# A seven-product down projection for the first chunk of the feed-forward block, with GpSimd making part of the operand sums

### What does this kernel compute?

```python
def swiglu(x, w_gate, w_up, w_down):
    return (jax.nn.silu(x @ w_gate) * (x @ w_up)) @ w_down
...
for i in range(DEPTH):
    h = rms_norm(x, g_mix[i])
    y = mixer(i, h)            # convolution in layer 0, attention in layer 1
    x = x + y
    x = x + swiglu(rms_norm(x, g_ffn[i]), w_gate[i], w_up[i], w_down[i])
```

### Which lines change?

The chunks become 8, 6 and 8 planes. In the first chunk, of both layers, the down projection is done in quads too: two output planes and a pair of column tiles, seven products of half the depth (4 planes) each, 12 quads in all. Each product is added to X by VectorE as it ends, and later products of a quad go on accumulating in the same PSUM bank. The sums of hidden planes overwrite HS: VectorE makes those of the first pair, GpSimd those of the second and third. HS is therefore saved to DRAM beforehand and loaded back afterwards by SyncE's queue. GpSimd makes the sums of the down weights in WS. The hidden planes and down weights change from bf16 to fp16.

```diff
-FF_GROUPS = [list(range(0, 6)), list(range(6, 14)), list(range(14, 22))]
+FF_GROUPS = [list(range(0, 8)), list(range(8, 14)), list(range(14, 22))]
...
+DOWN_QUADS = [(mp, p) for p in range(NPR) for mp in range(NCH // 2)]
+DOWN_FIRST = [("u1", 0), ("v1", 0), ("w", 0), ("u1", 1), ("u2", 0), ("v1", 1), ("v2", 0), ("u3", 0),
+              ("u2", 1), ("w", 1), ("u4", 0), ("v2", 1), ("u3", 1)]
+DOWN_LATER = [("u1", 0), ("v1", 0), ("u4", -1), ("u2", 0), ("w", 0), ("v2", 0), ("u3", 0)]
+
+
+def down_order():
+
+    out = [(what,) + DOWN_QUADS[n] for what, n in DOWN_FIRST]
+    for n in range(2, len(DOWN_QUADS)):
+        out += [(what,) + DOWN_QUADS[n + back] for what, back in DOWN_LATER]
+    return out + [("u4",) + DOWN_QUADS[-1]]
...
+    HSD = nc.dram_tensor("HSD", [2, NPR, 128, 12 * 374], F16, kind="Internal").ap()
...
+            def tile_sum_ready(gi, p, what):
+
+                pe.wait_ge(*at("hsum", l, p, what))
+                if gi and what != 3:
+                    pe.wait_ge(*at("hback%d" % p, l, max(g for g in SEVEN if g < gi)))
...
+                sums, hs = WS[:, down_set(gi, mp), mp % 2], HS[l, p]
+                half = len(FF_GROUPS[gi]) // 2
+                low, high, made = slice(0, half), slice(half, 2 * half), "dsum_v" if p == 0 else "dsum_p"
+                first = what in ("w", "u1", "v1")
...
+                if what == "u1":
+                    pe.wait_ge(*at("prod", l, filled(gi, 0, False), p))
+                    lhs, rhs = w1[:, low], SF[:, low, a0:a1]
+                elif what == "w":
+                    pe.wait_ge(*at("prod", l, filled(gi, 1, False), p))
+                    lhs, rhs = w1[:, high], SF[:, high, a0:a1]
+                elif what == "v1":
+                    pe.wait_ge(*at(made, l, gi, p, 1))
+                    pe.wait_ge(*at("dwsum", l, gi, mp, 1))
+                    lhs, rhs = sums[:, 0], hs[:, 0]
+                elif what == "u2":
+                    pe.wait_ge(*at("down_part", *key, "u1"))
+                    pe.wait_ge(*at(made, l, gi, p, 2))
+                    pe.wait_ge(*at("dwsum", l, gi, mp, 2))
+                    lhs, rhs = sums[:, 1], hs[:, 1]
+                elif what == "v2":
+                    pe.wait_ge(*at("down_part", *key, "v1"))
+                    pe.wait_ge(*at("dwsum", l, gi, mp, 4))
+                    pe.wait_ge(*at("prod", l, filled(gi, 1, True), p + NPR))
+                    lhs, rhs = sums[:, 2], SF[:, high, b0:b1]
+                elif what == "u3":
+                    pe.wait_ge(*at("down_part", *key, "u2"))
+                    pe.wait_ge(*at(made, l, gi, p, 3))
+                    pe.wait_ge(*at("dwsum", l, gi, mp, 3))
+                    lhs, rhs = w2[:, low], SF[:, low, b0:b1]
+                else:
+                    pe.wait_ge(*at("down_part", *key, "u3"))
+                    pe.wait_ge(*at(made, l, gi, p, 4))
+                    lhs, rhs = w2[:, high], hs[:, 2]
+                for k in range(half):
+                    mm = e.matmul(ps[:, b, 0:n], lhsT=lhs[:, k, :], rhs=rhs[:, k, :], start=first and k == 0,
+                                  stop=k == half - 1, skip_group_check=not first)
+                mm.then_inc(*done("down_" + what, *key))
...
+                if gi in SEVEN:
+                    for what, mp, p in down_order()[:-1]:
+                        down_product(gi, what, mp, p)
...
+            def add_down(gi, before, what, mp, p):
+
+                key = (l, gi, mp, p)
+                m = 2 * mp + (what in ("u4", "v1", "u3"))
+                c0, c1 = tiles[p if what in ("u1", "w", "u4") else p + NPR]
+                dve.wait_ge(*at(*before))
+                if what in ("w", "u3", "v2"):
+                    dve.wait_ge(*at("down_part", *key, {"w": "u1", "u3": "v1", "v2": "u2"}[what]))
+                dve.wait_ge(*at("down_" + what, *key))
+                e.tensor_tensor(out=X[:, m, c0:c1], in0=X[:, m, c0:c1], in1=ps[:, bank[("down_" + what[0],) + key], 0:c1 - c0],
+                                op=ALU.add).then_inc(*done("down_part", *key, what))
...
+                last = gi in SEVEN and 2 * jp + 1 == FF_GROUPS[gi][-1]
                 if not begun:
                     add_part("sum11", "copy11", "gate", "11", "w", jp, p)
                 add_part("sum11", "copy11", "up", "11", "w", jp, p)
+                if last and p == 1:
+                    hidden_sum(gi, 1)
+                    hidden_sum(gi, 2)
...
+                if last and p == 1:
+                    hidden_sum(gi, 4)
+                    hidden_sum(gi, 3)
...
+            pool.wait_ge(*at("up_u4", l, last if mp >= 2 else last - 1, NPR - 1))
...
+        def hidden_sum(l, gi, p, what):
+
+            half, hs = len(FF_GROUPS[gi]) // 2, HS[l, p]
+            low, high = slice(0, half), slice(half, 2 * half)
+            (a0, a1), (b0, b1) = TILES[l][p], TILES[l][p + NPR]
+            if what == 1:
+                pool.wait_ge(*at("up_u4", l, FF_GROUPS[gi][-1] // 2, p))
+                pool.wait_ge(*at("hsave%d" % p, l))
+                pool.wait_ge(*at("prod", l, filled(gi, 0, True), p + NPR))
+                out, one, less = hs[:, 0, low], SF[:, low, b0:b1], SF[:, low, a0:a1]
+            elif what == 2:
+                pool.wait_ge(*at("dsum_p", l, gi, p, 1))
+                pool.wait_ge(*at("prod", l, filled(gi, 1, True), p + NPR))
+                out, one, less = hs[:, 1, low], SF[:, high, b0:b1], hs[:, 0, low]
+            elif what == 3:
+                pool.wait_ge(*at("dsum_p", l, gi, p, 1))
+                pool.wait_ge(*at("prod", l, filled(gi, 1, True), p + NPR))
+                out, one, less = SF[:, low, b0:b1], SF[:, high, b0:b1], SF[:, low, b0:b1]
+            else:
+                pool.wait_ge(*at("dsum_p", l, gi, p, 2))
+                out, one, less = hs[:, 2, low], SF[:, high, a0:a1], hs[:, 1, low]
+            e.tensor_tensor(out=out, in0=one, in1=less, op=ALU.subtract).then_inc(*done("dsum_p", l, gi, p, what))
...
+                if m == 3:
+                    down_sums(l, gi, 0)
+                    down_sums(l, gi, 1)
+                elif m == 4:
+                    for what in (1, 3, 2):
+                        hidden_sum(l, gi, 1, what)
+                elif m == 7:
+                    hidden_sum(l, gi, 1, 4)
+                    down_sums(l, gi, 2)
+                    down_sums(l, gi, 3)
+                    for what in (1, 2, 4, 3):
+                        hidden_sum(l, gi, 2, what)
...
+        def keep_tile_sums(l):
+
+            for p in range(NPR):
+                for what in (1, 2, 4):
+                    sp.wait_ge(*at("hsum", l, p, what))
+                n = TILES[l][p][1] - TILES[l][p][0]
+                e.dma_start(out=HSD[l, p, :, 0:12 * n], in_=HS[l, p][:, :, :, :].rearrange("p a b c -> p (a b c)")
+                            ).then_inc(*landed("hsave%d" % p, l))
+            for gi in SEVEN:
+                for p in range(NPR):
+                    sp.wait_ge(*at("hsave%d" % p, l))
+                    sp.wait_ge(*at("down_u4", l, gi, NCH // 2 - 1, p))
+                    n = TILES[l][p][1] - TILES[l][p][0]
+                    e.dma_start(out=HS[l, p][:, :, :, :].rearrange("p a b c -> p (a b c)"), in_=HSD[l, p, :, 0:12 * n]
+                                ).then_inc(*landed("hback%d" % p, l, gi))
...
```

More of the change, by code:

```diff
@@ L231, with filled @@
 PLAIN = [(j, ti) for p in range(NPR) for j in range(2) for ti in (p, p + NPR)]
+SEVEN = (0,)
+DOWN_QUADS = [(mp, p) for p in range(NPR) for mp in range(NCH // 2)]
[7 more added lines that the diff above has]
+    return out + [("u4",) + DOWN_QUADS[-1]]
+def filled(gi, part, right):
+    half = len(FF_GROUPS[gi]) // 2
+    plane = half * (part + 1) - 1
+    return FF_GROUPS[gi][0] + (plane - 1 if right and plane % 2 else plane)
 def follower(order, at):
@@ L343, in build_once @@
     SB = mk("SB", [NCH, NT], BF16, "S", 0)
+    SF = mk("SF", [NCH, NT], F16, "S", 0)
     WR = mk("WR", [NW, 8, 128], BF16, "W", 0)
@@ L459, in tap_parts, with down_set @@
         return parts
+    def down_set(gi, mp):
+        return (FF_GROUPS[gi][-1] // 2 + 1 + mp // 2) % 2
     def tensor_program(e):
@@ L486, in weight @@
             pe.wait_ge(*at("w%d" % (n % NW), n))
-            return (WF if piece[0] in ("gate", "up") else WR)[:, n % NW]
+            return (WF if piece[0] in ("gate", "up", "down") else WR)[:, n % NW]
         def norm_sums(ni, ti):
@@ L572, in part_product @@
                 j = 2 * jp
+                gi = next(i for i, grp in enumerate(FF_GROUPS) if j in grp)
                 (a0, a1), (b0, b1) = tiles[p], tiles[p + NPR]
@@ L592, in part_product @@
                     pe.wait_ge(*at("wsum", kind, l, jp, 1))
-                    pe.wait_ge(*at("hsum", l, p, 1))
+                    tile_sum_ready(gi, p, 1)
                     lhs, rhs = sums[:, 0], hs[:, 0]
@@ L597, in part_product @@
                     pe.wait_ge(*at("wsum", kind, l, jp, 2))
-                    pe.wait_ge(*at("hsum", l, p, 2))
```

(109 more changed lines are left out.)

### Where does the old version spend its time?

One profiled execution on the slowest core, in us unless ns is written; L12 is line 12 of the kernel. 1 busy time (PEld: TensorE's weight loads), 2 busy tenths in 40 slices (PEclk: granted clock), 3 DMA queues, 4 the chain that ended last, 5 costly groups with the idle time before them and its releaser, 6 DMA issues.

```text
span 1417.1 us, 27424 instructions; the slowest of 8 cores (1414.1 to 1417.1 us)
## 1 busy us (share of the span) xinstructions
PE 1372.9 (97%) x8774; PEld 812.6 (57%) x8774; DVE 864.2 (61%) x1611; ACT 619.7 (44%) x1246; POOL 365.4 (26%) x457
## 2 busy tenths in 40 slices
PE   5899999999999999999999999999999999999997
PEld 1345555666666666666656444456666666666655
DVE  2766566776655554455577457778665665456655
ACT  3522223435215540255445678863521552045565
POOL 1000001033044412333101222213315430335115
PEclk9999999999999999999999999999999999999999
DMA  8459334031232232223624998863122222222235
GB/s 198 128 66 149 45 46 61 12 50 23 38 45 31 38 50 34 31 39 51 67 27 65 142 136 134 135 98 60 24 40 44 38 46 47 38 31 44 38 79 190
DMA packets 62825, 94.16 MB, mean 66 GB/s; under 512 B 15680, under 2 KB 31680, under 8 KB 62656
## 3 DMA queue, kind: packets, MB, share of 16 engines
q0 software_dynamic: 45696, 68.86, 33.5%
q1 hardware_dynamic: 16992, 23.54, 6.9%
HBM read 148.96 MB, written 14.30 MB: 115 GB/s over the span
## 4 chain that ended last, share of the span: by engine, by line
PE 90%; DVE 3%; issue 2%; DMA 2%; ACT 2%; SPq 0%; POOL 0%; DVEq 0%; ACTq 0%; POOLq 0%
PE ps L615 36%; PE ps L542 26%; PE ps L525 11%; PE ps L747 8%; PE ps L566 4%; DMA X<-xT 1%; DVE H L1126 1%; PE ps L809 1%; PE ps L774 1%; PE ps L814 1%; PE ps L503 1%; PE ps L715 1%; DMA WR<-wp 0%; PE ps L499 0%; DVE HF L1126 0%
## 5 line engine op out<-in xcount | busy, mean ns | idle before, releaser
L542 PE MATMUL ps<-SB,WR 128*128 128x374 bf16 (+7 forms) x2496 | 389.2, 317 | 0.7 <-DVE X L1126 0.7
L542 PEld LDWEIGHTS ps<-SB,WR 128*128 128x128 bf16 x2496 | 240.0, 97 | 146.9 <-issue 1.2
L1182 DVE TENSOR_TENSOR X<-X,ps 128x374 f32<-128x374 f32 (+7 forms) x336 | 177.7, 532 | 157.1 <-PE ps L542 157.1
L615 PE MATMUL ps<-HF,WF 128*128 128x352 f16 (+2 forms) x1440 | 241.1, 316 | 0.1
L1514 POOL DMA_DIRECT2D WR<-wp x170 | 90.4, 533 | 557.1 <-PE ps L615 196.4
L952 ACT ACTIVATE G<-ps 128x352 f32<-128x352 f32 (+2 forms) x180 | 84.5, 473 | 281.5 <-PE ps L615 253.4
L525 PE MATMUL ps<-H,WR 128*128 128x448 bf16 (+1 forms) x960 | 192.0, 358 | 8.8 <-DVE H L1126 8.4
L1214 DVE TENSOR_TENSOR G<-G,ps 128x352 f32<-128x352 f32 (+2 forms) x180 | 90.9, 530 | 165.1 <-PE ps L615 111.6
L615 PEld LDWEIGHTS ps<-HF,WF 128*128 128x128 f16 x1440 | 139.3, 97 | 82.6 <-issue 1.0
L615 PE MATMUL ps<-HS,WS 128*128 128x352 f16 (+2 forms) x960 | 158.1, 317 | 0.1
L525 PEld LDWEIGHTS ps<-H,WR 128*128 128x128 bf16 x960 | 93.6, 98 | 106.2 <-issue 22.3
(11 more groups left out here) (123 smaller groups left out, 1465.5 us busy)
## 6 DMA issues: line engine op xcount, KB each, us to landing
WR<-wp POOLq DMA_DIRECT2D x154, 256.0 KB, 5.4
WF<-wp POOLq DMA_DIRECT2D x80, 256.0 KB, 4.8
X<-xT SPq DMA_DIRECT2D x8, 448.0 KB, 12.0
X<-xT SPq DMA_DIRECT2D x4, 896.0 KB, 17.2
Bscr<-REP SPq DMA_DIRECT2D x1, 3072.0 KB, 36.4
WR<-wp POOLq DMA_DIRECT2D x16, 192.0 KB, 4.3
WA<-wp POOLq DMA_DIRECT2D x8, 256.0 KB, 7.7
X<-xT SPq DMA_DIRECT2D x8, 225.0 KB, 8.4
```

The lines of the kernel that those rows point to most:

```text
L542: mm = e.matmul(ps[:, b, 0:n], lhsT=w[:, k, :], rhs=src[:, k, c0:c1], start=k == 0, stop=k == npl - 1)
L615: mm = e.matmul(ps[:, b, 0:n], lhsT=lhs[:, k, :], rhs=rhs[:, k, :], start=first and k == 0, stop=k == 3, skip_group_check=not first)
L1182: e.tensor_tensor(out=X[:, m, c0:c1], in0=X[:, m, c0:c1], in1=ps[:, bank[(kind,) + key + (m, ti)], 0:c1 - c0], op=ALU.add).then_inc(*done( ...
```

### How long did it take before?

| what | value |
|---|---|
| median of 3 runs | 1419.17 us (1418.53 to 1419.21) |
| the profiled execution | 1418.63 us, its span 1417.1 us |
| TensorE busy | 1372.9 us, 97% of the span |
| VectorE busy | 864.2 us, 61% |
| ScalarE busy | 619.7 us, 44% |
| GpSimd busy | 365.4 us, 26% |
| granted TensorE clock, slowest core | 0.995 |
| chain that ended last | TensorE 90%, of it line 615 (gate and up products) 36%, line 542 (all plain projections) 26% |

### Faster or slower?

Run time went up by 0.55%.

The changed kernel takes 1428.02 us (median of 6 runs, 1422.36 to 1428.45) against 1419.19 us before: ratio 1.0055, 95% interval 1.0044 to 1.0067. It is slower by 0.55% (the medians alone give 0.62%), where 1409.5 us was forecast. Medians and ratios are of runs in the faster of the chip's two states only.

What follows compares the result with a forecast made beforehand. The prediction took TensorE to bound the kernel where the change acts: 14.7 us of matmuls saved, less 5 us lost (2.5 us per layer and junction of the slower kind), gives 9.7 us, so 1409.5 us, range 1405 to 1416.

Steps and rivals of the forecast that it cites:

- 96 matmuls less are 14.7 us: Down parts of both layers: 48 fewer matmuls each, 7.6 us in layer 0 and an estimated 7.1 us in layer 1.
- VectorE keeps up, since its four sums cost 3.7 us in one step and delay it by 1.5 us: First pair's sums, about 0.93 us each, in one 8.9 us step; delay regained next step; quad additions 3.7 against TensorE's 4.4 us.
- Nothing changes outside the two first chunks: Stages behind the first chunks: the prediction gave no term for them, only losses per layer and junction.
- GpSimd's sums take 3.4 to 4.2 us each, and the third quad's weight sums come 0.5 to 4 us late: First chunk's down part: three hidden sums precede issue of the last down weights, a fourth precedes the third quad's weight sums.
- The weights of the next chunk come just in time or 1 to 4 us late: End of the down part: weights issued only as last quads free slots, then eight weight sums; at most 4 us late.
- The load back of HS takes near 17 us: Load of HS for the third pair, over 1 MB: near 17 us, about the time it has.
- The way to the other side: slow GpSimd sums, 8 us lost per layer: Sums at 5.4 us each, layers waiting for them and HS, 16 us in all: 1420.5 us; slower by over 0.2%: 0.05.

### Why was the prediction wrong?

**Main cause.** GpSimd's long sums of hidden planes, placed where VectorE finishes the first chunk, hold VectorE up; VectorE then frees PSUM banks and operands late, and TensorE stands still. In the changed kernel VectorE products that read both operands from SBUF took 1.8 to 4.0 us instead of 0.54 us beside GpSimd sums of 2.9 to 3.6 us, and TensorE stood still for up to 3.2 us at a time. With those GpSimd sums cut to 8 columns the time fell from 1428.0 to 1410.9 us, which also takes away GpSimd's own time; with the sums whole in work but cut into four instructions each it fell to 1419.7 us; with VectorE's own sums cut to 8 columns instead it stayed at 1428.2 us. The Trainium skill, page "SBUF — State Buffer", section "Who interferes with whom", says that a VectorE instruction with two SBUF inputs contends with a GpSimd instruction that reads SBUF, and it calls the pair of ports that they share an exclusive lock. The trace agrees: products with one operand in PSUM kept their 0.5 us, and with GpSimd's sums cut into four pieces the waits shrank to 0.7 us at most. It also shows a wait longer than one instruction: 4.04 us for a product that began beside a sum of 2.86 us and ended only behind the weight sum that followed.

The kernel before showed the same already. First the longest of VectorE's sums of HS and one of the same size with no GpSimd sum beside it, then what GpSimd did beside the first (start us, us):

```profile
296.12 1.79 DVE L1176 TENSOR_TENSOR HS<-HF,HS 128x1496 f16<-128x1496 f16 x1
...
312.20 0.93 DVE L1176 TENSOR_TENSOR HS<-HF,HS 128x1496 f16<-128x1496 f16 x1
```

```profile
294.18 2.95 POOL L1482 TENSOR_TENSOR WS<-WF,WS 128x512 f16<-128x512 f16 x2
297.09 2.95 POOL L1482 TENSOR_TENSOR WF<-WF 128x512 f16<-128x512 f16 x2
```

In that kernel, on that core, all VectorE sums of this line took 0.88 to 0.94 us with no GpSimd sum beside them and 1.01 to 1.88 us with one.

**Second cause.** The new down part takes 36 PSUM banks where the old one took 48, which shifted a round-robin count. In the plain step of layer 1, untouched by the diff, TensorE's next bank became the one freed by the fourth product and not by the first: 5.3 to 5.8 us of standstill instead of 1.1 us, on all cores, and a granted clock of 0.50 right behind it. Moving the count on by 12 brought the stage from 36.8 back to 31.5 us. The time fell by 8.1 us, to 1419.95 us (the average core's by 4.9 us), or, without GpSimd's sums, by 6.0 us.

**The sum of both** closes the account: without either the kernel took 1404.9 us, 13.5 us under the kernel before, and 23.1 us under the changed one. With all work kept, GpSimd's sums in four pieces each and the count moved on, it took 1414.5 us, 3.9 us under the kernel before.

Step by step:

- *96 matmuls less are 14.7 us.* Right: 13.5 us came out once both causes were gone. The 1.2 us between may lie in the 0.8 us of waits for weight sums; the rest was not traced.
- *VectorE keeps up, since its four sums cost 3.7 us in one step and delay it by 1.5 us.* This is the step that failed. The work was counted right (a sum takes 0.93 us undisturbed), but VectorE and GpSimd were added up separately, as if they did not meet. There was a warning in the kernel before: VectorE's sums of HS had a median of 928 ns and a maximum of 1795 ns, and GpSimd's sums of 512 columns ranged from 1.15 to 1.84 us. I read the spread as GpSimd's own slowness and scaled it; it was contention, and it acts on VectorE too.
- *Nothing changes outside the two first chunks.* The sum had no term for the stages behind, and gave no reason. The plain step of layer 1 lost 5.3 us to the shifted count of banks.
- *GpSimd's sums take 3.4 to 4.2 us each, and the third quad's weight sums come 0.5 to 4 us late.* The sums took 2.9 to 3.6 us, less than the estimate where undisturbed. In the changed kernel the lateness was hidden behind VectorE's; it came to light with GpSimd's sums in four pieces, as a wait of 1.84 us for the last down weights.
- *The weights of the next chunk come just in time or 1 to 4 us late.* Just in time: 0.4 us of waiting in all on the slowest core, 1.8 us at most on another.
- *The load back of HS takes near 17 us.* It took 5.1 us. The row it was scaled from is of the kernel's start, where other loads run beside it. TensorE never waited for it.
- *The way to the other side: slow GpSimd sums, 8 us lost per layer.* The size was near the truth (7.6 and 7.1 us were given back), but by luck, since the path was another: VectorE, not GpSimd, was what TensorE waited for. The chance of 0.05 was far too low for a range that left out an untouched stage and any meeting of the two engines.

### What carries over to other kernels?

Before giving GpSimd elementwise work, look at what VectorE does in the same microseconds: products with both operands in SBUF wait for a GpSimd instruction to end, so long instructions belong where VectorE reads PSUM or is idle, or are cut into short ones (8.3 us here for the same work, 4.9 us on the average core). A change in the number of banks that one stage takes shifts a round-robin for all stages behind it; compare the first wait of every later stage, also where the code is the same, and pin the rotation at a point where all banks are free. Where a row's maximum is twice its median, as 1795 ns against 928 ns here, look at what ran beside the longest one.

### What did the runs show of the hardware that was not expected?

- A wait of VectorE can go on over the border between two GpSimd instructions (4.04 us, beside one of 2.86 and one of 1.15 us), while with GpSimd's sums in pieces of one plane it waited 0.7 us at most. What decides this was not tested.
- Taking 3.7 us of work per layer off VectorE gained nothing (1428.20 us): its longest product grew from 4.04 to 5.20 us.
- Eight cores with the same program differ by 5 us in layer 0 (454.1 to 459.6 us), depending on whether one GpSimd sum starts just ahead of or just behind one VectorE product; the kernel's time is that of the unlucky ones.
- The same pause of TensorE did not always bring the clock down. Behind 2.23 us the granted clock was 1.00 on three cores (four matmuls in 0.79 us) and 0.54 to 0.68 on four (four matmuls in up to 1.45 us). Behind 5.3 to 5.8 us it was 0.50 on all eight, and the 128 matmuls that followed took 20.98 us on core 5, against 19.27 us in the kernel with the count moved on.
